# RWKV blocks 1 to 3: the step of the triangular inverse from 16 to 32 rows as TensorE products, and the pieces of the block build dealt anew over the scan's steps and edges

## The chip, the cores and the metric

The kernel runs on one core of a Trainium2 chip. The metric is the time of one execution in device microseconds; the kernel before took 1735.49 us (median of 3 runs, 1735.21 to 1740.81). The engines are TensorE (PE in the rows, its weight loads PEld), VectorE (DVE), ScalarE (ACT), GpSimd (POOL) and SyncE (SP), each with its own instruction stream; they wait for one another through semaphores.

## The reference

Two layers of a hybrid encoder, 512 tokens, width 1024, float32. Of each layer only the RWKV-7 group of the token mixer matters here, 8 heads of 64, in both directions:

```python
def step(state, inp):                      # once for every token, every head
    r_t, w_t, k_t, v_t, kk_t, a_t = inp
    sa = jnp.einsum('bhvk,bhk->bhv', state, -kk_t)
    state = (state * w_t[:, :, None, :]
             + sa[..., None] * (kk_t * a_t)[:, :, None, :]
             + v_t[..., None] * k_t[:, :, None, :])
    y = jnp.einsum('bhvk,bhk->bhv', state, r_t)
    return state, y
...
y_f, k_f = direction(xw_f, xa_f, 0, False)
y_b, k_b = direction(xw_b, xa_b, 1, True)
y = y_f + y_b
```

The rest of a layer is attention in four heads, the projections before and after, and a gated MLP.

## The kernel before

The recurrence is computed in chunks of 64 tokens. A **block** is two heads in both directions, so a layer has RB = 4 blocks, 0 to 3; a block has NCH = 8 chunks, and with two heads and two directions NM = 32 unit lower triangular matrices of 64x64. Inside a chunk the removal terms form such a triangular system, so every block needs the inverses of its 32 matrices. They are built in levels: rows 1 to 7 of each 8x8 piece one after the other on VectorE (`inverse_8`), 8 to 16 on VectorE (`inverse_16_first`, `_second`, `_end`), 16 to 32 on VectorE (`inverse_32_first`, `_mid`, `_second`, `_end`: large broadcast multiplies at line 1669, each followed by a reduction), then a transpose to the layout XD (`inverse_out`, line 1755), and 32 to 64 on TensorE (`level_turn` line 563, `level_low` 572, `level_join` 584) with ScalarE's copies between (lines 1162, 1168, 1175). The diagonal pieces are copied to XT, half by VectorE (`diagonal`, line 1761), half by ScalarE (line 1154).

The scan of a layer is four **rounds**. Round `cur` runs block `cur` through its 8 steps (s = 0 to 7), and, if there is a next block, builds it at the same time (`build`): key and bonus products, the triangle matrices (`rwkv_triangle`, line 539, copied by line 1132), the inverse. It also prepares the decay and rate of the block after that (`early`, lines 525, 1091 to 1118) and finishes the block before (`trail`, `tail_*`). A step is a cycle between engines: TensorE applies the state (line 661), ScalarE copies the right-hand side (1196), TensorE solves with the inverse (680), ScalarE copies the result (1203), TensorE updates the state (690) and the output (698), VectorE scales the state (1772). Around the cycle stand the next chunks' products (623, masked by VectorE in 1766), values (646) and token transposes (636 to 639, copied by 1191). Between two rounds stands the **edge**: the first products and token transposes of the new block, in round 0 the four sums of the attention's output norm (603), in rounds 1 and 2 three dummy matmuls, `keep_clock` (line 556, here six instructions), then the level turn, low and join products, and the first solve. A round thus goes from solve 0 to the next block's solve 0.

The order in every engine's stream is written out by hand: what `rwkv_round` and `level_rest` of an engine issue, in that order. A wait on a semaphore holds all that is behind it on the same engine. `own(steps, instruction, name)` lets an instruction raise its group's semaphore; `at(name, round)` is the value that stands for that instruction in a round, `before` the same in the round before. PS[0] to PS[7] are the eight PSUM banks; bank 5 and 6 serve the triangle, bonus, early and tail products by turns.

## Time and profile before

| | |
|---|---|
| median of 3 runs | 1735.49 us |
| the profiled execution's own time | 1733.67 us |
| its span | 1731.7 us |
| TensorE busy, matmuls | 1587.6 us, 92% |
| VectorE busy | 1005.6 us, 58% |
| ScalarE busy | 741.4 us, 43% |
| layer 0: rounds 0, 1, 2, 3 begin (first solve) | 266.3, 312.1, 361.0, 403.5 us |
| layer 1: the same | 1107.2, 1154.9, 1202.9, 1246.8 us |

The rows below are read from the trace of the profiled execution, whose times count from the start of its span. A matmul in float32 is two instructions here (a transpose is one). The durations of matmuls overlap, since they are pipelined; what counts is the distance from start to start. The clock of TensorE has two levels in the rows, 1.2 and 2.4 GHz; a group that takes 0.45 us at the upper one takes 0.69 at the lower.

### The profile page before, as it was taken

To read this page: it belongs to the slowest core of one execution; us is meant where nothing else is said; L and a number is where in the kernel's file an instruction comes from. 1 tells how busy PE (TensorE), PEld (TensorE's weight loads), DVE (VectorE), ACT (ScalarE), POOL (GpSimd) and SP (SyncE) were. 2 spreads that over 40 slices of the span, in tenths; PEclk is the share of its full clock that TensorE was granted. 3 is DMA by queue.
4 is the path that set the end of the run, shared out by engine and by line. 5 is a ranking of instruction groups with operands and counts; after the bars stand their busy time and mean duration, and the time that the engine had idled before them with its cause. 6 is when DMAs were issued, how large, how long until landed. Compare 5 with 4: busy or idle time off the path is not lost.

```text
span 1731.7 us, 29143 instructions
## 1 busy us (share of the span) xinstructions
PE 1587.6 (92%) x11824; PEld 1176.8 (68%) x11824; DVE 1005.6 (58%) x1525; ACT 741.4 (43%) x1217; POOL 291.8 (17%) x124
## 2 busy tenths in 40 slices
PE   2899998988989999989989999998898999999997
PEld 0667446666768888877757764565666888887885
DVE  6676787885256677744342358778732544444333
ACT  3454556665443322322234555576563333223222
POOL 1233000001312212212213410000012222122220
PEclk8899999998999999999989999989999999999999
DMA  8355011000325555533404210100012222222221
GB/s 316 110 214 196 16 50 39 3 3 2 136 83 194 194 188 183 186 132 111 148 1 145 83 40 1 38 2 3 2 53 95 73 97 97 97 97 73 97 97 73
DMA packets 34657, 163.06 MB, mean 94 GB/s; under 512 B 3840, under 2 KB 4096, under 8 KB 25856
## 3 DMA queue, kind: packets, MB, share of 16 engines
q1 hardware_dynamic: 34560, 161.65, 26.7%
q8 instruction: 75, 1.23, 0.3%
q14 instruction: 22, 0.18, 0.0%
HBM read 159.54 MB, written 2.10 MB: 93 GB/s over the span
## 4 chain that ended last, share of the span: by engine, by line
PE 54%; issue 30%; DVE 6%; ACT 5%; POOL 4%; DMA 1%; POOLq 0%; DVEq 0%; ACTq 0%; SPq 0%
PE bank L509 8%; PE bank L511 8%; PE bank L510 8%; PE bank_pair L509 3%; PE bank_pair L511 3%; PE bank_pair L510 3%; POOL work_parts L2152 2%; PE bank_pair L623 2%; POOL proj_weights_parts L2147 2%; PE bank L680 1%; PE bank L661 1%; PE bank L646 1%; PE bank L869 1%; PE bank L690 1%; PE bank L636 1%
## 5 line engine op out<-in xcount | busy, mean ns | idle before, releaser
L509 PE MATMUL bank<-work_parts,y_mix_parts 128*128 128x512 f32 x792 | 316.8, 400 | 22.0 <-DVE work_parts L1876 10.3
L1889 DVE TENSOR_TENSOR work_parts<-work,y_mix_parts 128x1024 fp32r<-128x1024 f32 x66 | 169.6, 2570 | 254.8 <-ACT y_mix_parts L1048 254.8
L511 PE MATMUL bank<-work_parts 128*128 128x512 f32 x792 | 316.5, 400 | 0.0
L2147 POOL TENSOR_TENSOR proj_weights_parts<-proj_weights,proj_weights_hi_parts 128x1024 fp32r<-128x1024 f32 x54 | 132.6, 2461 | 795.3 <-ACT proj_weights_hi_parts L1044 711.4
L2152 POOL TENSOR_TENSOR work_parts<-work,y_mix_parts 128x1024 fp32r<-128x1024 f32 x66 | 159.1, 2410 | 612.2 <-ACT y_mix_parts L1048 612.2
L1048 ACT ACTIVATE y_mix_parts<-work 128x1024 fp32r<-128x1024 f32 x132 | 133.0, 1054 | 261.6 <-DMA work<-mlp_dram 251.9
L510 PE MATMUL bank<-work_parts,y_mix_parts 128*128 128x512 f32 x528 | 209.2, 396 | 0.0
L509 PEld LDWEIGHTS bank<-work_parts,y_mix_parts 128*128 128x128 f32 x792 | 151.6, 191 | 59.7 <-issue 25.3
L511 PEld LDWEIGHTS bank<-work_parts 128*128 128x128 f32 x792 | 151.2, 191 | 35.9
L509 PE MATMUL bank<-work_parts,proj_weights_hi_parts 128*128 128x512 f32 x272 | 111.9, 411 | 26.7 <-DVE work_parts L1876 24.4
L510 PEld LDWEIGHTS bank<-work_parts,y_mix_parts 128*128 128x128 f32 x528 | 100.1, 190 | 24.2
L511 PE MATMUL bank<-work_parts,proj_weights_parts 128*128 128x512 f32 x272 | 108.3, 398 | 0.0
L510 PE MATMUL bank<-mixer_inputs_parts,y_mix_parts 128*128 (+1 forms) x264 | 106.1, 402 | 0.0
L511 PE MATMUL bank_pair<-work_parts 128*128 128x512 f32 x264 | 105.0, 398 | 0.0
L509 PE MATMUL bank_pair<-work_parts,y_mix_parts 128*128 128x512 f32 x264 | 104.5, 396 | 0.0
L1497 ACT ACTIVATE work<-work 128x512 f32<-128x512 f32 x44 | 27.8, 633 | 156.1 <-DVE work L2087 156.1
L1540 DVE CUSTOM_DVE_ANT_0 work<-work,c_act 128x1024 f32<-128x1024 f32 x64 | 75.6, 1218 | 14.2 <-DMA work<-ada_dram 14.2
L510 PE MATMUL bank<-work_parts,proj_weights_hi_parts 128*128 128x512 f32 x208 | 83.3, 401 | 0.0
L509 PEld LDWEIGHTS bank<-work_parts,proj_weights_hi_parts 128*128 128x128 f32 x272 | 51.9, 191 | 44.4 <-issue 28.9
L509 PE MATMUL bank_pair<-work_parts,proj_weights_hi_parts 128*128 128x512 f32 x160 | 71.5, 447 | 5.1 <-POOL proj_weights_parts L2147 5.1
L510 PE MATMUL bank_pair<-work_parts,y_mix_parts 128*128 128x512 f32 x176 | 69.1, 393 | 0.0
L511 PE MATMUL bank_pair<-work_parts,proj_weights_parts 128*128 128x512 f32 x160 | 64.2, 401 | 0.0
(300 smaller groups left out, 2945.9 us busy)
## 6 DMA issues: line engine op xcount, KB each, us to landing
work<-mlp_dram SPq DMA_DIRECT2D x66, 1024.0 KB, 4.9
work<-ada_dram SPq DMA_DIRECT2D x64, 512.0 KB, 4.8
proj_weights<-tiles_dram SPq DMA_DIRECT2D x57, 512.0 KB, 3.6
x_res<-ada_dram SPq DMA_DIRECT2D x24, 512.0 KB, 5.0
x_res<-x_dram SPq DMA_DIRECT2D x2, 2048.0 KB, 10.6
mixer_inputs<-ada_dram SPq DMA_DIRECT2D x8, 512.0 KB, 17.6
work<-mlaw_dram SPq DMA_DIRECT2D x4, 640.0 KB, 4.6
out_dram<-x_res SPq DMA_DIRECT2D x8, 256.0 KB, 2.2
```

Source lines behind the costliest of these rows:

```text
L509: mm(out, w_hi, x_hi, start=start, stop=False)
L510: mm(out, w_hi, x_lo, start=False, stop=False)
L511: return mm(out, w_lo, x_hi, start=False, stop=stop)
L623: last = mm(PS[3 + e][half, d * P:(d + 1) * P], BK[p][d][rows, s, h, :], ZR[p][d][rows, s, :, :].rearrange("p a t -> p (a t)"), start=True ...
L636: pe.transpose(PS[7][:, d * P:(d + 1) * P], BK[p][d][:, s, :, :].rearrange("p a t -> p (a t)"), ident)
L646: last = mm(corner(PS[0], d, e), GR[s % 3][:, e, d, 0:C], TV[s % 2][:, 1, d, e * C:(e + 1) * C], start=(d == 0), stop=(s == 0), skip_group ...
L1048: F(MW_H[q][:, half], MW_IN[q][:, half], ACT.Identity).then_inc(msp_a.sem, msp_a.one(f"h{half}"))
L1497: F(TH[q], CV[q], ACT.Tanh, scale=0.5).then_inc(up_a.sem, up_a.one(f"th{q}"))
L1540: dve.tensor_tensor_reduce(out=slots[u], in0=slots[u], in1=CACT, scale=0.5, scalar=0.0, op0=ALU.mult, op1=ALU.add, accum_out=dots[:, u:u + ...
L1889: TTT(MW_L[q][:, 1], MW_IN[q][:, 1], plain(MW_H[q][:, 1]), ALU.subtract).then_inc(msp_v.sem, msp_v.one("l1"))
L2147: pool.tensor_tensor(ring_l[s], ring[s], plain(ring_h[s]), ALU.subtract).then_inc(spl_q.sem, spl_q.one(f"t{s}"))
L2152: pool.tensor_tensor(MW_L[q][:, 0], MW_IN[q][:, 0], plain(MW_H[q][:, 0]), ALU.subtract).then_inc(msp_q.sem, msp_q.one("l0"))
```

## The change

For blocks 1 to 3 of each layer (`it % RB` not 0) the step from 16 to 32 rows is done otherwise. VectorE stops at 16 rows: after "x8" it transposes the 16 left columns into X0N (`nat`), and `inverse_out` transposes the whole with the lower left corner zero (`corner_clear` sets it once a layer). TensorE then computes the corners in two products in bank 5, `sixteen_low` in step 6 and `sixteen_join` in step 7, 64 calls each, and ScalarE copies them, T to T16, Z0 and Z1 into XD. Block 0 of a layer keeps the old way.

Around it, work is placed anew. VectorE: keys and bonus of every block in step 0, `inverse_in` in step 1, `inverse_8` in steps 2 and 3, the 16-row step in steps 3 and 4, `inverse_out` in step 5; the edge holds the diagonals, queries and removals in another order. ScalarE: `factor` in step 0, the copy "x22" in step 5 where it was in step 4, no "low", "ra" and "rb" for blocks 1 to 3; `out_norm_log` before the exponentials of the edge; growth, shrink, rate and the level copies interleaved; the diagonals behind the join copies and the triangle last. TensorE: the wait for "x161" and `keep_clock` are gone, the turn waits for Z1, the rate products (`rwkv_early(..., 1)`) are behind the turn, and the triangle's first half is behind the join and the token transposes.

```diff
             def inverse_second(it):
                 act.wait_ge(inv_v.sem, inv_v.at("x8", it))
                 own(inv_a, F(sixteen_of(lower, 528), sixteen_of(upper, 0), ACT.Identity), "x22")
+                if it % RB:
+                    return
                 for name, half in (("ra", upper), ("rb", lower)):
...
-            def keep_clock(it, stage, count):
-                pe.wait_ge(inv_v.sem, inv_v.at(stage, it))
-                for _ in range(count):
-                    mm(PS[1][:, :], ident, scan_mask, start=True, stop=True)
+            def sixteen_low(it, early):
+                pe.wait_ge(nat_v.sem, nat_v.at("nat", later(it)))
+                if early:
+                    pe.wait_ge(ear_a.sem, ear_a.at("W0", it + 1))
+                else:
+                    pe.wait_ge(bon_v.sem, bon_v.at("bon", it))
+                for m in range(NM):
+                    for q in range(2):
+                        rows = slice(32 * q, 32 * q + 32)
+                        last = mm(PS[5][rows, 16 * m:16 * m + 16], LB[rows, m, 0:32], X0N[rows, m, :], start=True, stop=True)
+                own(six_p, last, "T")
+
+            def sixteen_join(it):
+                pe.wait_ge(six_a.sem, six_a.at("T", later(it)))
+                pe.wait_ge(inv_v.sem, inv_v.at("out", it))
+                for m in range(NM):
+                    for q in range(2):
+                        rows = slice(32 * q, 32 * q + 32)
+                        last = mm(PS[5][64 + 32 * q:80 + 32 * q, 16 * m:16 * m + 16], T16[rows, m, :], XD[rows, m, 16:32], start=True, stop=True)
+                own(six_p, last, "Z")
...
             def level_turn(it):
                 pe.wait_ge(inv_v.sem, inv_v.at("out", it))
+                if it % RB:
+                    pe.wait_ge(six_a.sem, six_a.at("Z1", later(it)))
...
@@ level_rest (TensorE)
                 level_low(it)
+                level_join(it)
+                scan_tokens(it, b, 1)
                 if early:
                     rwkv_triangle(it + 1, 0)
-                level_join(it)
-                scan_tokens(it, b, 1)
...
@@ rwkv_round (TensorE)
                     scan_solve(it, s)
+                    if build and s == 6:
+                        sixteen_low(new, early)
+                    if build and s == 7:
+                        sixteen_join(new)
...
                     scan_gram(new, 0)
-                    if early:
-                        rwkv_early(new + 1, nxt + 1, 1)
                     pe.wait_ge(sc_a.sem, sc_a.at(f"SA{NCH - 1}", it))
                     if cur == 0:
                         out_norm_sums(l)
-                    pe.wait_ge(inv_v.sem, inv_v.at("x161", new))
                     scan_tokens(new, nxt, 0)
                     pe.wait_ge(tl_a.sem, tl_a.at("y", it))
                     if cur == 0:
                         pe.wait_ge(on_a.sem, on_a.at("ln", l))
-                    else:
-                        keep_clock(new, "join", 3)
                     level_turn(new)
+                    if early:
+                        pe.wait_ge(six_a.sem, six_a.at("Z1", later(new)))
+                        rwkv_early(new + 1, nxt + 1, 1)
                     level_rest(new, nxt, early)
...
@@ rwkv_round (ScalarE), the steps
                     if build and cur and s == 0:
+                        for d in D2:
+                            factor(new, nxt, d)
                         triangle(new, 1)
-                    if build and s == 1:
-                        inverse_rows(new)
+                    if build and s == 6:
+                        sixteen_low(new)
+                    if build and s == 7:
+                        sixteen_join(new)
...
-                    if build and s == 4:
+                    if build and s == 5:
                         inverse_second(new)
...
@@ rwkv_round (ScalarE), the edge as it is after the change
+                tail_take(it)
+                if cur == 0:
+                    out_norm_log(l)
+                if early:
+                    grown(new + 1, 0)
+                if build:
+                    scan_ring(new, 0)
+                    level_turn(new)
+                if early:
+                    shrunk(new + 1, 0)
+                if build:
+                    level_low(new)
+                if early:
+                    early_rate(new + 1, nxt + 1)
+                    grown(new + 1, 1)
+                if build:
+                    scan_state(new, 0)
+                    level_join(new)
+                    for q in range(2):
+                        diagonal(new, q)
+                if early:
+                    shrunk(new + 1, 1)
+                    triangle(new + 1, 0)
...
@@ inverse_16_end (VectorE)
                 dve.wait_ge(inv_v.sem, inv_v.at("x8", it))
+                if it % RB:
+                    dve.wait_ge(lev_p.sem, lev_p.before("Z1", it))
+                    dve.wait_ge(big_v.sem, big_v.at("clear", it // RB))
+                    settle(dve, "dve")
+                    own(nat_v, dve.transpose(X0N[0:64].rearrange("p m t -> p t m"), XL[0:64, 0:512].rearrange("p (c i) -> p c i", c=16)), "nat")
+                    return
...
@@ rwkv_round (VectorE)
                         if s == 0:
-                            if cur == 0:
-                                for d in D2:
-                                    keys(new, nxt, d)
-                                bonus(new, nxt)
+                            for d in D2:
+                                keys(new, nxt, d)
+                            bonus(new, nxt)
+                        if s == 1:
                             for half in range(2):
                                 inverse_in(new, half)
                             inverse_half(new)
-                        if s == 1:
-                            inverse_8(new, 1, 5)
                         if s == 2:
-                            inverse_8(new, 5, 8)
+                            inverse_8(new, 1, 7)
+                        if s == 3:
+                            inverse_8(new, 7, 8)
                             inverse_16_first(new)
-                        if s == 3:
                             inverse_16_second(new)
-                            inverse_16_end(new)
                         if s == 4:
                             bonus_end(new, nxt)
-                            inverse_32_first(new)
+                            inverse_16_end(new)
                         if s == 5:
-                            inverse_32_mid(new)
-                        if s == 6:
-                            inverse_32_second(new)
+                            inverse_out(new)
...
-                            inverse_32_end(new)
-                            inverse_out(new)
```

## Rows read from the trace of the kernel before

**Rows 1.** The page: busy time, share of the span, instructions of each engine.

```profile
PE 1587.6 (92%) x11824; PEld 1176.8 (68%) x11824; DVE 1005.6 (58%) x1525; ACT 741.4 (43%) x1217; POOL 291.8 (17%) x124
```

**Rows 2.** Timeline of VectorE, layer 0, round 0, step 0 (start, us, line, releaser).

```profile
268.71 0.68 DVE L1640 TENSOR_TENSOR work<-work,mixer_inputs 128x512 f32<-128x512 f32 x1
...
272.74 1.94 DVE L1676 STREAM_TRANSPOSE work<-work 64x512 f32<-64x512 f32 x2
...
275.04 0.29 DVE L1772 TENSOR_TENSOR rstd<-bank,chunk_ends 128x128 f32<-128x128 f32 x1
```

**Rows 3.** Timeline of VectorE, layer 0, round 1, steps 4 to 7.

```profile
333.40 2.28 DVE L1669 TENSOR_TENSOR work<-work 128x2048 f32<-128x2048 f32 x1
...
337.83 2.27 DVE L1731 TENSOR_REDUCE work<-work 128x128 f32<-128x2048 f32 x1
...
341.08 1.82 DVE L1669 TENSOR_TENSOR work<-work 128x512 f32<-128x512 f32 x2
...
347.24 1.78 DVE L1745 TENSOR_REDUCE lane_inverse<-work 128x64 f32<-128x512 f32 x2
...
349.54 2.08 DVE L1755 STREAM_TRANSPOSE work<-lane_inverse 64x1024 f32<-64x1024 f32 x1 [0.26 <-DVE lane_inverse L1747]
```

**Rows 4.** Timeline of TensorE's matmuls, layer 0, rounds 0 to 2 with their edges.

```profile
275.38 0.69 PE L661 MATMUL bank<-rstd,work 64*64 64x64 f32 x8 [3.10 <-DVE rstd L1772]
...
296.03 0.45 PE L680 MATMUL bank<-rstd,work 64*64 64x64 f32 x8 [0.52 <-ACT rstd L1196]
...
303.74 1.09 PE L563 MATMUL bank<-constants,work 32*32 32x32 f32 x32 [0.43 <-ACT mixer_inputs L1303]
...
309.06 1.70 PE L584 MATMUL bank<-work 32*32 32x32 f32 x64 [0.30 <-ACT work L1168]
...
339.27 0.45 PE L680 MATMUL bank<-rstd,work 64*64 64x64 f32 x8 [0.64 <-ACT rstd L1196]
...
342.94 0.45 PE L680 MATMUL bank<-rstd,work 64*64 64x64 f32 x8 [0.21 <-ACT rstd L1196]
...
349.12 0.41 PE L636 MATMUL bank<-constants,work 128*128 128x128 f32 x2 [2.82 <-issue]
...
349.59 4.44 PE L556 MATMUL bank<-constants 128*128 128x512 f32 x6
...
353.96 1.10 PE L563 MATMUL bank<-constants,work 32*32 32x32 f32 x32
...
355.97 1.20 PE L572 MATMUL bank<-work 32*32 32x32 f32 x64
...
357.10 1.22 PE L539 MATMUL bank<-work 64*32 64x64 f32 x64
...
381.24 0.45 PE L661 MATMUL bank<-rstd,work 64*64 64x64 f32 x8
...
388.90 0.45 PE L680 MATMUL bank<-rstd,work 64*64 64x64 f32 x8
...
396.27 1.10 PE L563 MATMUL bank<-constants,work 32*32 32x32 f32 x32
```

**Rows 5.** Timeline of ScalarE, layer 0, the edges of rounds 0 to 2.

```profile
301.66 1.28 ACT L1303 ACT_TABLE_LOAD   x1
...
312.86 0.56 ACT L1203 ACTIVATE work<-bank 64x128 f32<-64x128 f32 x2 [0.88 <-PE bank L680]
...
341.27 1.32 ACT L1097 ACTIVATE work<-work,constants 128x512 f32<-128x512 f32 x2
...
355.72 1.28 ACT L1154 ACTIVATE work<-work 32x512 f32<-32x512 f32 x2
...
358.60 1.06 ACT L1132 ACTIVATE work<-bank 64x512 f32<-64x512 f32 x2
...
361.52 0.56 ACT L1203 ACTIVATE work<-bank 64x128 f32<-64x128 f32 x2 [0.63 <-PE bank L680]
...
386.37 1.28 ACT L1231 ACT_TABLE_LOAD   x1
```

More of the change, by code:

```diff
@@ L1176, in level_join @@
                                  ACT.Identity), f"Z{e}")
-            def level_rest(it, early):
-                for q in range(2):
-                    diagonal(it, q)
-                level_low(it)
-                scan_state(it, 0)
-                if early:
-                    triangle(it + 1, 0)
-                level_join(it)
             def scan_ring(it, s):
@@ L1754, in inverse_out, with corner_clear @@
+                if it % RB:
+                    dve.wait_ge(inv_a.sem, inv_a.at("x22", it))
+                else:
+                    dve.wait_ge(big_v.sem, big_v.at("join", it // RB))
                 settle(dve, "dve")
                 own(inv_v, dve.transpose(XD[0:64].rearrange("p m t -> p t m"), XL[0:64, 0:1024].rearrange("p (c i) -> p i c", c=32)), "out")
+            def corner_clear(it):
+                dve.wait_ge(inv_v.sem, inv_v.at("out", it))
+                own(big_v, dve.memset(square(XL, 16, 16, 16, lower), 0.0), "clear")
@@ L1856, in edge @@
                 if early:
+                    queries(new + 1, nxt + 1, 0)
+                scan_ring(new, 1)
+                if early:
+                    removals(new + 1, nxt + 1, 0)
                     queries(new + 1, nxt + 1, 1)
                     removals(new + 1, nxt + 1, 1)
-                scan_ring(new, 1)
-                if early:
-                    for d in D2:
-                        keys(new + 1, nxt + 1, d)
-                    bonus(new + 1, nxt + 1)
             def out_norm_rows(l):
```

81 lines of the change are left out of this document (43 added, 38 removed).

## The prediction

> **What bounds the kernel now.** I read the page first: TensorE is busy 92% of the span and VectorE 58% [rows 1], so VectorE time counts only where TensorE waits for it. The change touches the RWKV scan alone (two layers, four rounds each, rounds 0 to 2 of which also build the next block), so I then read its timelines, engine by engine, to see which one holds the others where. In steps 1 to 5 TensorE's groups stand edge to edge, 3.1 us a step and 4 to 5 with an extra product, and VectorE fits in between. It holds TensorE at three kinds of place. (a) Round 0, step 0: keys and bonus (268.71 to 272.74) and the input transposes lie ahead of the state product, which comes at 275.04 [rows 2]; TensorE stood 3.10 us and then ran that step at the lower clock (0.69 for a group that is 0.45 at 2.4 GHz) [rows 4]. (b) The end of rounds 1 and 2: the token transposes wait for step "x161" of the inverse, at 349.02 [rows 3], 2.82 us idle; the clock keepers behind it take 4.44 us at 1.2 GHz though "out" is there at 351.6 [rows 3, 4]. (c) The edge, from the level turn (353.96) to ScalarE's copy of the solve of step 0 (361.52): a chain TensorE, ScalarE, TensorE, ScalarE, with little slack on ScalarE [rows 4, 5].
>
> **What goes from VectorE.** Per built block: 2.28 + 2.27 + 1.82 + 1.78 and three small copies, some 8.8 us [rows 3]; one 64x512 transpose comes back, half of the pair of 1.94 [rows 2], 1.0. That is 7.8 us, six times 47 us in all, but only what stood at (a) and (b) is on the path. The corner's clearing (64x256, once a layer) lies beside attention; without that cover it costs 0.3 us.
>
> **The two new products, the size in doubt.** Each is 64 calls of 32x16 by 16 columns, two instructions a call. Nearest rows: line 572, 32 calls at 32 columns in 1.13 us (355.97 to 357.10), 35 ns a call; line 661, 4 calls at 64 columns, 0.45 less the 0.22 that the last one lasts, 58 ns a call; line 539, 32 calls at 64 columns that alternate over two banks, (1.22 - 0.22)/32 = 31 ns [rows 4]. So at 64 columns the calls into two banks overlap, and those into one do not. The new calls all write bank 5: no overlap. Straight down from 58 and 35 to 16 columns gives 24 ns (1.5 us for 64 calls); halving gives 1.13 us; no gain at all under 32 columns gives 2.26 us. No row has weights wider than its columns, as the first product has (32 against 16), so I take 1.8 us for it, and 1.3 us for the second, whose weights are 16 wide: 3.1 us a round, between 2.3 and 4.5. Less than nothing is excluded, it is added work ahead of waits.
>
> The Trainium skill says in TensorEngine Tiling, Gotcha 1, that different row tiles cannot access the same PSUM bank at once. The trace agrees (31 against 58 ns). Had it not held, the two row groups would overlap, the pair would cost some 1.6 us, and the whole sum would come out 9 us lower.
>
> **Steps 5 to 7.** *Product 1* stands in step 6 between solve and update. The update that follows waits for ScalarE's copy of the solve anyway, which hides some 0.5 of the 1.8: the update is 1.3 late. The product's copy to T16 (0.53, half of line 1132's pair) is ahead of the early shift (1.32) on ScalarE, and the step 7 copy R7 already came right behind that one (341.27 to 342.59, solve 7 at 342.94), so solve 6 to solve 7 goes from 3.67 (339.27 to 342.94) to 5.55 [rows 4, 5]: +1.9 in rounds 0 and 1, +1.4 in round 2, which has no early shift. *The copy x22* (0.4) moves ahead of early_decay in step 5: +0.4 in rounds 0 and 1. *Product 2* hides half in the 0.66 us in which TensorE waits for ScalarE in step 7; its two copies (1.1) are ahead of the copy of y, for which the turn waits: the turn comes 3.55 us after solve 7 in rounds 1 and 2. That replaces 11.0 (342.94 to 353.96) and, in round 2, 7.4 (388.90 to 396.27): -7.5 and -3.8. In round 0 the four norm sums (3.7) and the logarithm are behind it, 7.1 for 7.7 (296.03 to 303.74) [rows 4]: -0.6.
>
> **The edge gets longer.** All on the one chain, round 1, turn to copy of solve 0, now 7.56 [rows 4, 5]: the rate product (1.1, two calls of K = 64) now stands between turn and level_low: +1.1. early_rate (1.25) and one growth (0.5) stand between ScalarE's low and join copies; the join products (1.2) hide most: +0.6. The two diagonal copies (1.28) move behind the join copies and the solve waits for them: +1.3. The second shrink and the triangle's copies (0.5 + 1.06) move ahead of the copy of solve 0: +0.9. Sum +3.9, so 11.5. Round 0 goes from 9.1 (303.74 to 312.86) to 11.9, +2.8; in round 2 of these only the diagonals are there, half in the time that ScalarE had over: +0.7. VectorE's edge gives nothing back: the solve waited for ScalarE, not for it.
>
> **Keys and bonus** move from the edge to step 0 in rounds 1 and 2: 4.03 us [rows 2]. Their factors are now made on ScalarE in that step (1.5, behind two copies). Keys end 4.6 and bonus 6.0 us after the copy of solve 0; the state product of step 1 comes at 6.7. Covered by 0.7 us; gone, it costs what it is late. Inverse steps dealt anew: at most 3.8 us of VectorE in a step that lasts 4.0 (step 3, with the bonus product), 3.1 in the others: free.
>
> **Table loads.** Round 0's logarithm now comes before growth and rate, an exponential and a tanh. A load (1.28) stood before the logarithm at 301.66, another at 386.37 ahead of an exponential that follows a logarithm [rows 5]. So two more loads a layer: one in round 0's edge (in the 11.9 above), one in round 1's step 1, where it holds the copy R2: +0.7. In round 2 the same place gains 0.4, from the copy "low" that is gone. The Trainium skill, ScalarE: Activation LUTs, What ACT_TABLE_LOAD costs, puts a switch at 2.66 us with its drain; the rows show 1.28. By the page the two would cost some 5 us more in all, by the rows nothing more.
>
> **Round 0, (a).** inverse_in moves to step 1: the state product of step 1 comes at 272.74 instead of 275.04, TensorE stands 0.7 us instead of 3.1: -2.3, and the step no longer runs at 1.2 GHz: -1.3.
>
> **The clock.** The low stretches in the trace follow idle or thin work: 275.4 after 3.10 us idle, round 0's edge (line 584 at 309.06, 1.70 for what takes 1.20 [rows 4]). Round 1's edge was at 2.4 GHz behind the keepers. Without them and with ScalarE in charge I expect it low; step 0 then takes 1.3 us longer, as between rounds 0 and 1. Bounds: 0 to 1.8.
>
> **Sum**, a layer. Round 0: -3.6 + 0.4 + 1.9 - 0.6 + 2.8 = +0.9. Round 1: +0.7 + 0.4 + 1.9 - 7.5 + 3.9 + 1.3 = +0.7. Round 2: -0.4 + 1.4 - 3.8 + 0.7 = -2.1. Layer: -0.5; both: -1.0 (layer 1 shows the same pattern). The profiled execution took 1733.67 us (span 1731.7 and 2.0 around it), 1.8 under the median 1735.49. 1733.67 - 1.0 = 1732.7, and 1.8 on it: **1734.5**.
>
> **Rivals.** *Faster.* The products cost half of line 572's (1.13 each, 0.84 less a round, six rounds: -5.1) and round 1's edge keeps its clock (-1.3 a layer, -2.6): -8.7 with the sum, 1726.8. For it: array time goes with columns in the rows; against: weights of 32, and edges with waits that let the clock fall. An edge shorter by 1 us each, where ScalarE's order hides more than I have it, does the same: -6. 0.34.
> *Slower.* A call costs 35 ns whatever its columns are: 2.26 for each product, 1.4 more a round, +8.5, with the sum 1743. Place: between solve and update of step 6, between solve 7 and the turn. It decides from a pair of 4.1 us (3.1 + (5.2 + 1.0)/6). The same mechanism is reached through the clock: at 1.2 GHz line 584's 32 calls take some 1.6 us, 51 ns a call, so a pair in a low stretch costs 2.8 us more, and two or three rounds of six are enough. For it: steps 6 and 7 have waits; against: those waits left the clock high in all rounds shown. 0.28.
> *It doesn't do what it says:* VectorE's 47 us go, and the time is moved into ScalarE's edge. That is my forecast itself, within 0.3%: 0.38.
>
> **Numbers.** 0.3% is 5.2 us, about what a measurement of this kernel can tell from no change. Faster 0.34, same 0.38, slower 0.28. The forecast's own range is 1730.3 to 1740.7; with both other cases, 1725 to 1744.
>
> **What would show it.** Right: VectorE's busy time 45 to 48 us less; TensorE no longer idle before step 2 of round 0; no wait at the token transposes; turn to copy of solve 0 of 11 to 12 us in rounds 0 and 1; lines of the two products at 1.8 and 1.3 us; two more table loads a layer. Wrong: products at 1.1 or 2.3 us; steps 6 and 7 at 1.2 GHz; ScalarE idle in the edge; VectorE late for a state product in steps 1 to 5.

## The result and the profile after

The changed kernel is slower: median 1744.81 us (1738.92 to 1752.8, 20 runs) against 1732.72 (1728.13 to 1740.81, 20 runs) of the kernel before. The ratio is 1.0066, with a 95% interval of 1.0051 to 1.0081: 12.1 us slower where 1.0 us faster was forecast, and 0.8 us above the upper end of the range. The profiled execution has a span of 1742.7 us against 1731.7.

Busy time by engine, from the page of the changed kernel (it answers to [rows 1]):

```profile
PE 1602.6 (92%) x13336; PEld 1197.0 (69%) x13336; DVE 972.5 (56%) x1479; ACT 744.3 (43%) x1221; POOL 293.8 (17%) x124
```

VectorE does 33 us less, TensorE 15 us more. The span is longer by less than TensorE's work grew, so the busy shares alone don't tell what happened. The Trainium skill, Perfetto Trace Analysis, Identifying the Most-Contended Engine, says that the share of time in which TensorE is busy with matmuls is a poor measure of how near it is to its bound, since matmuls are pipelined. The profiles agree in so far as both show 92%.

The two scans, first copy of step 0 to the last of step 31, as windows (columns: us, busy time of PE, PEld, DVE, ACT, POOL with instructions, mean granted clock as a share of 2.4 GHz, DMA share, GB/s). Before, layers 0 and 1:

```profile
266.80:433.70 166.90, 145.03 (x2906) 105.47 (x2898) 125.40 (x225) 106.91 (x233) 5.26 (x2) 0.93 0.03 11
1107.70:1276.90 169.20, 147.02 (x2906) 108.27 (x2898) 125.55 (x224) 107.01 (x233) 5.26 (x2) 0.91 0.03 11
```

After:

```profile
269.10:438.90 169.80, 152.45 (x3662) 115.71 (x3652) 104.05 (x200) 108.32 (x235) 5.25 (x2) 0.91 0.03 11
1112.70:1287.60 174.90, 155.36 (x3662) 117.93 (x3653) 103.33 (x200) 108.59 (x236) 5.26 (x2) 0.88 0.03 10
```

The scans are 8.6 us longer; the rest of the span's 11.0 lies ahead of them, in projections that the change leaves alone (the first scan starts anywhere from 264.4 to 271.7 us in the kernels of this study). Read the clock column with the length: 2 x (1 - PEclk) x length is the time at 1.2 GHz. By the trace's clock records it is 23.9 + 30.7 = 54.6 us before and 30.7 + 41.0 = 71.7 us after. Times at 1.2 GHz below are of the two scans of one profiled execution, unless they are said to be of the whole program.

To see where, I cut each round as the prediction does: **A** from the copy of solve 0 to solve 6, **B** solve 6 to solve 7, **C** solve 7 to the level turn, **D** turn to the next copy of solve 0. Each is a difference of two starts in the timelines; both layers, rounds 0 to 2:

| leg | before | after | change | forecast |
|---|---|---|---|---|
| A | 155.0 | 146.7 | -8.3 | -2.4 |
| B | 20.9 | 33.7 | +12.8 | +10.4 |
| C | 50.5 | 38.0 | -12.5 | -23.8 |
| D | 51.0 | 68.7 | +17.7 | +14.8 |
| round 3 | 58.8 | 57.7 | -1.1 | 0 |
| sum | 336.2 | 344.8 | +8.6 | -1.0 |

C misses by most, though its wait is gone. TensorE after, layer 0, ends of rounds 0 and 1 (it answers to [rows 4]):

```profile
275.36 0.45 PE L684 MATMUL bank<-rstd,work 64*64 64x64 f32 x8 [0.81 <-DVE rstd L1832]
...
297.09 0.45 PE L704 MATMUL bank<-rstd,work 64*64 64x64 f32 x8 [0.91 <-ACT rstd L1229]
297.47 1.77 PE L576 MATMUL bank<-work 32*16 32x16 f32 x128
299.17 0.45 PE L722 MATMUL bank<-work 128*64 128x64 f32 x8
...
300.61 4.86 PE L626 MATMUL bank<-mixer_inputs,constants 128*128 128x512 f32 x8
...
306.29 1.11 PE L586 MATMUL bank<-constants,work 32*32 32x32 f32 x32 [0.39 <-issue]
...
344.21 0.45 PE L704 MATMUL bank<-rstd,work 64*64 64x64 f32 x8 [1.08 <-ACT rstd L1229]
344.59 2.20 PE L566 MATMUL bank<-work 32*32 32x16 f32 x128
346.72 0.45 PE L669 MATMUL bank<-work 128*64 128x64 f32 x8
...
347.71 2.08 PE L740 MATMUL bank<-mixer_inputs 128*128 128x512 f32 x2
...
350.79 0.45 PE L704 MATMUL bank<-rstd,work 64*64 64x64 f32 x8
351.16 1.77 PE L576 MATMUL bank<-work 32*16 32x16 f32 x128
...
354.86 1.10 PE L586 MATMUL bank<-constants,work 32*32 32x32 f32 x32 [0.36 <-ACT squares L1243]
...
360.42 1.55 PE L607 MATMUL bank<-work 32*32 32x32 f32 x64 [1.29 <-ACT work L1211]
...
362.94 1.93 PE L544 MATMUL bank<-work 64*32 64x64 f32 x64
```

What to see: the 3.10 us ahead of step 0 are 0.81; the products (L566, L576) are 64 calls each, 2.13 and 1.70 us from their start to the next group's; and behind one of them in each of the two rounds TensorE falls to half speed: behind product 2 in round 0, where part of the norm sums is slow (4.86 us, four calls, 3.70 at 2.4 GHz), and behind product 1 in round 1, where the gate product takes 2.08 (1.13 at 2.4 GHz, in the fence on layer 1 below). No idle time stands directly ahead of the slow rows, but 0.91 and 1.08 us stand ahead of the solves at 297.09 and 344.21. Behind product 2 in round 1 the clock stays high (the turn takes 1.10). The join products and the triangle after 360.42 are slow too (1.93 for what takes 1.22 in [rows 4]).

ScalarE after, same stretch (it answers to [rows 5]):

```profile
306.21 1.28 ACT L1134 ACT_TABLE_LOAD   x1
...
346.84 0.59 ACT L1182 ACTIVATE work<-bank 64x512 f32<-64x512 f32 x1 [1.57 <-PE bank L566]
...
350.46 0.28 ACT L1229 ACTIVATE rstd<-bank 128x128 f32<-128x128 f32 x1 [0.76 <-PE bank L684]
...
359.16 1.20 ACT L1211 ACTIVATE work<-bank 32x512 f32<-32x512 f32 x2 [1.89 <-PE bank L595]
...
363.32 1.26 ACT L1197 ACTIVATE work<-work 32x512 f32<-32x512 f32 x2
...
365.26 1.07 ACT L1158 ACTIVATE work<-bank 64x512 f32<-64x512 f32 x2
366.23 0.55 ACT L1236 ACTIVATE work<-bank 64x128 f32<-64x128 f32 x2
```

The copy of product 1 (346.84) stands ahead of step 7's copies. The diagonals (363.32) come behind the join copies, a shrink and the triangle's copies (365.26) behind them, and ScalarE has no idle time from 360.39 to the copy of solve 0 at 366.23: here its own queue sets the end of D. Turn to copy of solve 0 is 366.23 - 354.86 = 11.37.

Layer 1 has the same round with a different clock:

```profile
1193.14 1.13 PE L740 MATMUL bank<-mixer_inputs 128*128 128x512 f32 x2
...
1195.86 1.71 PE L576 MATMUL bank<-work 32*16 32x16 f32 x123
1199.04 0.22 PE L576 MATMUL bank<-work 32*16 32x16 f32 x5 [1.48 <-issue]
...
1201.19 1.88 PE L586 MATMUL bank<-constants,work 32*32 32x32 f32 x32 [0.34 <-ACT squares L1243]
...
1206.70 1.92 PE L595 MATMUL bank<-work 32*32 32x32 f32 x64
```

Here the low stretch starts at 1200.7, before the turn and behind a gap of 1.48 us in product 2 that the trace doesn't explain, and D is 14.69 instead of 11.37: the same instructions, 3.3 us for the clock alone.

### The profile page after: what moved, and what is told of

The parts are those of the page before. It is cut to its first block, busy times and chain, and to the rows that moved or that the text cites. A ratio compares the mean times of both kernels' runs of the same rounds, so it can differ in the third digit from the quotient of the medians.

```text
span 1742.7 us, 32173 instructions
## 1 busy us (share of the span) xinstructions
PE 1602.6 (92%) x13336; PEld 1197.0 (69%) x13336; DVE 972.5 (56%) x1479; ACT 744.3 (43%) x1221; POOL 293.8 (17%) x124
## 4 chain that ended last, share of the span: by engine, by line
PE 52%; issue 29%; ACT 7%; DVE 6%; POOL 4%; DMA 1%; POOLq 0%; ACTq 0%; DVEq 0%; SPq 0%
PE bank L514 8%; PE bank L516 8%; PE bank L515 8%; PE bank_pair L514 3%; PE bank_pair L516 3%; PE bank_pair L515 3%; POOL work_parts L2203 2%; POOL proj_weights_parts L2198 2%; PE bank_pair L646 1%; PE bank L704 1%; PE bank L895 1%; PE bank L928 1%; PE bank L805 1%; PE bank L929 1%; PE bank L669 1%
## 5 line engine op out<-in xcount | busy, mean ns | idle before, releaser
L514 PE MATMUL bank<-work_parts,proj_weights_hi_parts 128*128 128x512 f32 x272 | 111.7, 411 | 26.1 <-DVE work_parts L1926 23.7
```

The lines of the kernel that those rows point to most:

```text
L514: mm(out, w_hi, x_hi, start=start, stop=False)
```

## The experiments

Ratios are to the kernel before, measured beside each. Edits are against the changed kernel unless the label says "before".

**Theory:** the two products cost more than sized, by their length and by the clock that falls after such thin calls, and the new order on ScalarE costs the rest. **Rivals:** the bank that both row groups write; the keepers' absence alone; the length alone. Ratios and times rest on 6 to 12 executions of each kernel, the legs and rows on one profiled execution of it.

### Products as two wide calls each

```diff
-                for m in range(NM):
-                    for q in range(2):
-                        rows = slice(32 * q, 32 * q + 32)
-                        last = mm(PS[5][rows, 16 * m:16 * m + 16], LB[rows, m, 0:32], X0N[rows, m, :], ...)
+                for q in range(2):
+                    rows = slice(32 * q, 32 * q + 32)
+                    last = mm(PS[5][rows, :], ident[rows, 64:96], X0N[rows].rearrange("p m t -> p (m t)"), ...)
```

(and the same for the second, with `ident[rows, 64:80]`)

> The changed kernel, but each of the two products of blocks 1 to 3 is two calls of 512 columns with zero weights instead of 64 calls of 16 columns (the lower left 16x16 corners of the inverses are left zero). Each takes some 0.9 us and not 2.2 and 1.8, and it is wide work. Theory A (the products' length and, with it, the clock that falls behind such thin work make the loss): 2.2 us less a round, six rounds, 13 us, and fewer stretches at 1.2 GHz in the edges, 3 to 8 us more: from 1.0066 to about 0.994. Theory B (ScalarE's longer edge makes the loss, the products lie beside its waits): only the part before the update of step 6 shows, some 1 us a round, 6 us: about 1.003, and the stretches at 1.2 GHz stay.

0.9892 (0.9867 to 0.9916), 1713.62 us against 1733.57. Scans 320.3 us, of which 44.4 at 1.2 GHz; B falls from 33.7 to 25.6, C from 38.0 to 27.1, D only from 68.7 to 65.8. So the change with short wide stand-ins for its products is 20 us faster than the kernel before, and the real products take more than that back. It doesn't say whether by their length or by the clock.

### Wide calls of the same length

```diff
-                for m in range(NM):
-                    for q in range(2):
-                        rows = slice(32 * q, 32 * q + 32)
-                        last = mm(PS[5][rows, 16 * m:16 * m + 16], LB[rows, m, 0:32], X0N[rows, m, :], ...)
+                for q in range(2):
+                    rows = slice(32 * q, 32 * q + 32)
+                    for n in range(3 - q):
+                        last = mm(PS[5][rows, :], ident[rows, 64:96], X0N[rows].rearrange("p m t -> p (m t)"), ...)
```

(the second: two calls for each q)

> The changed kernel with the products replaced by wide calls with zero weights that last about as long as they did: five calls of 512 columns (2.2 us at 2.4 GHz) for the first, four (1.7 us) for the second; the lower left 16x16 corners are left zero. The wide pair of the first run was 1.8 us a round shorter than the thin one and gained 30 us on the changed kernel, 11 of which its length explains (six rounds). Theory A1 (thin calls let the clock fall, which costs the rest): at the same length and wide, the stretches at 1.2 GHz in the scans fall from 72 to 45 us or less and 10 to 18 us come back: 0.996 to 1.001. Theory A2 (only the length counts): 1.006 to 1.008, as the changed kernel.

0.9998 (0.9979 to 1.0017), 1735.67 us. Timeline of TensorE, round 0, steps 6 and 7, then the two scans' windows:

```profile
292.65 2.79 PE L566 MATMUL bank<-work,constants 32*32 32x512 f32 x10
...
298.41 1.90 PE L576 MATMUL bank<-work,constants 32*16 32x512 f32 x8
...
301.22 3.70 PE L626 MATMUL bank<-mixer_inputs,constants 128*128 128x512 f32 x8
```

```profile
269.40:436.30 166.90, 148.09 (x2950) 102.97 (x2942) 103.97 (x201) 108.00 (x235) 5.26 (x2) 0.95 0.03 11
1112.00:1280.40 168.40, 149.48 (x2948) 104.31 (x2940) 103.22 (x200) 107.97 (x235) 5.26 (x2) 0.94 0.03 11
```

TensorE is occupied as long as by the real products, even 0.7 us a round longer, and the loss against before is gone: the norm sums behind are at 3.70, the scans have 37.5 us at 1.2 GHz instead of 71.7 (54.6 in the kernel before). Against the changed kernel B is 2.3 us longer, C 5.7 shorter (1.5 of it the gap in layer 1, which is missing here), D 3.2 shorter and the rest 2.9 shorter. C in round 0 is 7.71 in both layers (9.20 and 10.88 in the changed kernel), D in round 1 is 11.36 in both (11.37 and 14.69). From here to the first experiment, 15.1 us of the scans, is in the main the length. Two reservations: the stand-ins multiply by zero weights, so calls of this shape with real data weren't tried; and they leave less time at 1.2 GHz than even the kernel before has, so they also do something of what the keepers did there.

### Two banks

```diff
-                        last = mm(PS[5][rows, 16 * m:16 * m + 16], ...)
+                        last = mm(PS[5 + 2 * q][rows, 16 * m:16 * m + 16], ...)
```

(both products; the copies read both banks, that of the first in two pieces; the first product also waits for bank 7, and the tokens for the last copy of the second)

> The changed kernel with the two row groups of each product writing to banks 5 and 7 instead of both to 5; ScalarE copies T in two pieces (0.5 us more), and the token transposes of the new block wait for the copy Z1. If the calls are held by their common bank (as 58 against 31 ns a call in the rows of line 661 and 539), the two products fall from 2.2 and 1.8 us to some 1.1 and 0.9, less 0.5 for the copy: 1.5 us a round, 9 us, 1.0066 to about 1.001. If loading the 32 weights or the issue holds them, they stay, and the copy costs 3 us: 1.008.

1.0105 (1.008 to 1.013), 1752.01 us. The rows that settle it:

```profile
294.76 2.20 PE L567 MATMUL bank<-work 32*32 32x16 f32 x128
...
301.03 1.89 PE L577 MATMUL bank<-work 32*16 32x16 f32 x128
```

2.20 and 1.89 where one bank gives 2.20 and 1.77: not shorter. The bank isn't what spaces these calls. Its B is 5.1 us longer than the changed kernel's, with the extra copy and the added waits in it, and 92.2 us are at 1.2 GHz; what each adds to the loss was not parted.

### Thin calls added to the kernel before

```diff
+                    if build and s == 6:
...
+                        for m in range(NM):
+                            for q in range(2):
+                                rows = slice(32 * q, 32 * q + 32)
+                                mm(PS[5][rows, 16 * m:16 * m + 16], LB[rows, m, 0:32], LB[rows, m, 0:16], ...)
+                    if build and s == 7:
+                        for m in range(NM):
+                            for q in range(2):
+                                rows = slice(32 * q, 32 * q + 32)
+                                mm(PS[5][64 + 32 * q:80 + 32 * q, 16 * m:16 * m + 16], LB[rows, m, 0:16], LB[rows, m, 16:32], ...)
```

(against the kernel before; the first group keeps the changed kernel's wait for its bank)

> The kernel before with 64 thin calls in step 6 and 64 in step 7 of rounds 0 to 2, of the products' shapes, whose results nobody reads; VectorE, ScalarE and the edges as they were. They lengthen solve 6 to solve 7 by 1.3 us a round (8 us) and, in round 0, the way to the turn by 0.9; in rounds 1 and 2 the turn waits for VectorE anyway, which takes back up to the whole of that: by length alone 3 to 5 us, 1.002 to 1.003. If thin calls let the clock fall wherever they are: more than 65 us at 1.2 GHz in the scans instead of 55, and 1.005 to 1.009.

1.0078 (1.0047 to 1.0109), 1747.26 us. The windows:

```profile
267.70:440.90 173.20, 156.97 (x3674) 118.02 (x3666) 126.25 (x224) 107.02 (x233) 5.26 (x2) 0.92 0.03 10
1110.50:1291.50 181.00, 164.99 (x3674) 122.85 (x3666) 125.93 (x224) 107.29 (x234) 5.25 (x2) 0.87 0.03 10
```

75.1 us at 1.2 GHz instead of 54.6, with nothing else moved: VectorE still does its share, the keepers still run. So thin calls alone lower the clock. They don't do it alone as far as the changed kernel: of the whole program, by the mean of every execution's granted clock, 144.3 us are at 1.2 GHz here, 130.2 in the kernel before beside it and 159.5 in the changed kernel. Nor does the run part length from clock. The scans are 18.1 us longer, B 12.6 and C 6.6; in the rounds whose steps 6 and 7 stay at 2.4 GHz, B is 4.41 for 3.15 and 5.24 for 3.6 to 3.7, which makes 8.9 us of length in B alone, where the expectation had 8 and let C take much of it back.

### The kernel before without its keepers

```diff
                     if cur == 0:
                         pe.wait_ge(on_a.sem, on_a.at("ln", l))
-                    else:
-                        keep_clock(new, "join", 3)
                     level_turn(new)
```

> The kernel before without its three dummy calls between the token transposes and the level turn in rounds 1 and 2, nothing else. They took 4.44 and 2.74 us and ended 2.3 and 0.7 us after the transpose they stood beside. If the clock that they keep is worth less than that: the turn comes up to 3 us a layer sooner, 0.998 to 0.999. If it is worth more, the edges of rounds 1 and 2 run at 1.2 GHz (1.3 to 2 us each): 1.001 to 1.002. For the change it says what leaving them out costs by itself.

1.0031 (1.0011 to 1.0051), 1739.58 us. The windows, and TensorE in the edge of round 1:

```profile
264.80:436.00 171.20, 147.02 (x2896) 110.52 (x2886) 126.18 (x225) 107.29 (x234) 5.26 (x2) 0.86 0.03 10
1107.50:1279.50 172.00, 147.59 (x2896) 111.04 (x2886) 125.64 (x225) 107.24 (x233) 5.26 (x2) 0.86 0.03 10
```

```profile
350.92 1.86 PE L563 MATMUL bank<-constants,work 32*32 32x32 f32 x32 [1.97 <-DVE work L1753]
...
354.39 1.92 PE L572 MATMUL bank<-work 32*32 32x32 f32 x64
```

95.6 us at 1.2 GHz, yet only 0.3% slower. In round 1 of layer 0 C falls by 2.2 us and D rises by 3.6. In the other edges of rounds 1 and 2, where the keepers ran at 2.4 GHz, C falls by 0.5 to 0.6 only and D rises by 2.6 to 3.0. Over both layers C is 4.0 us shorter, D 12.7 longer, the scans 7.0. So 41 us more at 1.2 GHz cost 7.0: the time at 1.2 GHz is no price by itself, it counts by what stands in it. As a term by itself the keepers' absence is some half of the loss (0.31% of 0.66%, with wide intervals). Whether it is as much in the changed kernel isn't shown: no run has the real products and the keepers together. There D differs from that of the wide calls of the same length, a kernel without keepers too, in one edge of six only (14.69 for 11.36), and that kernel ends level with before.

### Inputs later, in the kernel before

```diff
-                            for half in range(2):
-                                inverse_in(new, half)
-                            inverse_half(new)
+                            if cur:
+                                for half in range(2):
+                                    inverse_in(new, half)
+                                inverse_half(new)
```

(in round 0 the same calls stand in step 1)

> The kernel before with one part of the change alone: in round 0 the input transposes of the inverse and the half copy stand in step 1 behind the state product, not in step 0. The wait of 3.10 us before step 2 falls to 0.7 and the step runs at 2.4 GHz (in the changed kernel the part gains 3.2 and 4.2 us in round 0), but without the products VectorE has 8 us more to do in that round and was idle for 4.5 only: 1 to 3 us a layer stay at the turn, 0.997 to 0.999. If VectorE is the bound of the whole round, nothing stays: 1.000.

1.0002 (0.9985 to 1.0019), 1735.28 us. ScalarE's first row of step 1, round 0:

```profile
275.21 0.41 ACT L1141 ACTIVATE work<-work 64x256 f32<-64x256 f32 x1 [4.57 <-DVE work L1676]
275.65 0.28 ACT L1196 ACTIVATE rstd<-bank 128x128 f32<-128x128 f32 x1
```

The state product of step 1 no longer waits long, but ScalarE now stands 4.57 us for the transposes, with the copy that the next solve needs queued behind: leg A of round 0 is 27.3 us (26.1 and 27.0 before). The changed kernel has no such copy ahead of the solve's in that step, and makes A 22.9. So moving the inputs alone gains nothing; the gain in round 0 needs the rest of the new order too.

### ScalarE's order: diagonals before the level copies

```diff
                 if build:
+                    for q in range(2):
+                        diagonal(new, q)
                     level_low(new)
...
                     level_join(new)
-                    for q in range(2):
-                        diagonal(new, q)
```

> The changed kernel with one thing undone: ScalarE's two diagonal copies (1.26 us) stand ahead of its low copies again, where it waits for the low product. Theory B (ScalarE's chain in the edge sets the time): the time from turn to copy of solve 0 falls by 1.2 us in rounds 1 and 2 and by 0.5 in round 0, six edges, 6 us: 1.0066 to about 1.003. Theory A (products and clock): the same or 2 us.

1.0051 (1.0032 to 1.0069), 1742.21 us. In the edge of round 2, layer 1, D is 8.63 instead of 9.69. In rounds 0 and 1 of layer 0 it stays at 11.5 and 11.4: the triangle products (L544, 1.93 us at 1.2 GHz) are now last, and ScalarE waits for them with its triangle copies, which stand ahead of the copy of solve 0:

```profile
363.79 1.07 ACT L1158 ACTIVATE work<-bank 64x512 f32<-64x512 f32 x2 [1.09 <-PE bank L544]
```

The step of the prediction that charged +1.3 to the diagonals had the right work but not the next wait.

### ScalarE's order: the product's copy behind the tail

```diff
                     if build and s == 6:
                         sixteen_low(new)
```

(moved behind the tail's scale and the early shift of step 6)

> The changed kernel with ScalarE's copy to T16 at the end of its step 6, behind the tail's scale and the early shift, which it now holds up for 1.57 us. If that order makes the solve of step 7 late (TensorE waits 0.9 to 1.1 us for the copy R7 in rounds 0 and 1): solve 6 to solve 7 falls by 0.9 us in four rounds, nothing is lost in step 7, 3.6 us: 1.0045, and a little more if the clock likes the shorter wait. If the clock alone sets these steps: 1.0066 within 0.002.

1.0042 (1.0018 to 1.0065), 1738.01 us. B is 0.1 to 0.5 us shorter, not 0.9, in five of six rounds (round 0 4.66 and 5.06 for 5.17 and 5.45, round 1 of layer 1 5.24 for 5.69, round 2 5.24 for 5.38); in round 1 of layer 0, with a low stretch and a gap of 1.12 us inside product 1 (351.50), it is 8.06 for 6.57. The profiled execution took 1745.35 us, 7 above the median. The intervals of this, the one above and the changed kernel itself (1.0051 to 1.0081) overlap, so neither edit alone is shown to help.

### Wide fillers

```diff
                 level_low(it)
+                mm(PS[7][:, :], ident, scan_mask, start=True, stop=True)
                 level_join(it)
...
+                    if build and s == 7:
+                        mm(PS[7][:, :], ident, scan_mask, start=True, stop=True)
                     scan_solve(it, s)
```

> The changed kernel with one dummy call of 512 columns (two instructions, 0.45 us at 2.4 GHz) ahead of the solve of step 7 and one behind the low product, both in places where TensorE waits for ScalarE. If the clock that falls in steps 7 and the edges is a main part of the loss and idle time is its cause, the stretches at 1.2 GHz get fewer and 4 to 8 us come back: 1.002 to 1.004. If not, the time stays at 1.0066 or gets worse by up to 2 us.

1.004 (1.0018 to 1.0062), 1741.29 us. The clock is better, 44.4 us at 1.2 GHz, and D is 3.6 us shorter over the six edges; but B is 6.9 us longer, since the filler of step 7 stands ahead of a solve for which everybody waits. What the clock gives back, the filler takes. The ratio is below the changed kernel's 1.0066, but the intervals overlap.

### Three and four repairs together

```diff
                 level_low(it)
+                mm(PS[7][:, :], ident, scan_mask, start=True, stop=True)
                 level_join(it)
```

(with both edits of ScalarE's order)

> The changed kernel with three repairs at once: the copy to T16 last in ScalarE's step 6, the diagonals ahead of the low copies, and one dummy call of 512 columns (0.9 us) behind the low product, where TensorE waits 1.29 us for ScalarE. The first alone gave 1.0042, the second 1.0051, fillers at two places 1.004. If these causes are separate: 1.0066 - 0.0024 - 0.0015 - 0.0026, about 1.000. If they all act through the same stretches at 1.2 GHz, that is less: 1.002 to 1.004.

0.9983 (0.9961 to 1.0006), 1729.37 us against 1732.63. The windows:

```profile
268.40:433.70 165.30, 150.83 (x3670) 112.56 (x3662) 103.08 (x201) 108.68 (x235) 5.28 (x2) 0.95 0.03 11
1105.20:1273.40 168.20, 153.36 (x3670) 114.15 (x3661) 103.06 (x201) 108.74 (x235) 5.14 (x2) 0.93 0.03 10
```

D is 59.5 us where the changed kernel has 68.7, and 41.0 us are at 1.2 GHz. With x22 also put back behind the early decay:

> The kernel with the three repairs (0.9983) and a fourth: ScalarE's copy x22 in step 5 stands behind the decay's tanh, not ahead of it, where it makes the copy R6 0.4 us late in rounds 0 and 1. Copy of solve 0 to solve 6 falls by 0.4 us in four rounds, 1.6 us: 0.997 to 0.998, if the transpose to XD that waits for it still comes before the second product. If that transpose is late, nothing or a loss of 1 us. It also tells whether the repaired kernel is faster than both: the interval of the three repairs still reached 1.0006.

0.9984 (0.9962 to 1.0007), 1731.79 us against 1734.03. Both are faster than the changed kernel by 0.8%, and neither can be told from the kernel before. The fourth repair did nothing: A is 26.3 us in round 1 with it and without it (26.30 and 26.29), so the 0.4 us that the prediction charged to x22 isn't there.

### A wide call ahead of each product as well

```diff
+                mm(PS[5][0:32, :], ident[0:32, 0:32], scan_mask[0:32], start=True, stop=True)
                 for m in range(NM):
                     for q in range(2):
```

(on top of the three repairs; at the second product with `PS[5][64:96, :]`)

> The same with one wide dummy call of 32 rows and 512 columns (0.5 us) ahead of each of the two thin products. If a little wide work beside the thin calls is enough to keep the clock (wide calls in their place did it at the same length: 0.9998, 38 us at 1.2 GHz instead of 72), the stretches fall to 45 us or less, 6 to 8 us come back for some 4 us of length: 0.997 to 0.999. If the thin calls let it fall all the same, it is slower than the kernel with the three repairs by 0.002.

1.0148 (1.0106 to 1.019), 1760.95 us. The windows:

```profile
271.70:456.00 184.30, 172.21 (x3682) 125.34 (x3674) 103.30 (x201) 109.54 (x236) 5.26 (x2) 0.84 0.03 10
1128.10:1316.30 188.20, 176.06 (x3682) 127.31 (x3674) 103.24 (x201) 109.51 (x236) 5.25 (x2) 0.82 0.03 10
```

A clear miss. 126.3 us at 1.2 GHz, more than in any other kernel here (the profiled execution was the slowest of six, 1773.18 us; but by the mean of all six the whole program has 189.0 us there, too, and the kernel before 130.2), from wide calls on 32 rows that were to hold the clock; a 128-row call behind level_low helped in the experiment before. B is 10.5 us longer than with the three repairs, C 12.5, D 15.9. The calls themselves take little of it: from their start to the rest of the thin calls behind them it is 0.88 us (294.97 to 295.85) and 1.71 us (301.53 to 303.24) in round 0, some 15 us in six rounds, of 38.9 by which the scans are longer. Most of the rest goes with the clock. Why it fell so far wasn't settled: the calls use one of four row groups and also shift what follows, and no run parts the two.

## Why the prediction failed

**Right.** The idle time in round 0 went: A is 3.2 and 4.2 us shorter there, forecast -3.2. The token transposes wait for nothing. D is 11.37 in round 1 of layer 0 (14.69 in layer 1, with the low clock) and 11.62 in round 0, forecast 11.5 and 11.9; the sum's +14.8 for the edges stands in the run whose steps 6 and 7 kept the clock (65.5 - 51.0 = +14.5 in "same length"). That is in part luck: round 2 grew by 1.9 and 1.6 us there where 0.7 was forecast (the solve waits 1.50 us for the diagonals), and layer 1's edges had been longer than layer 0's before (10.04 and 8.22 for 9.12 and 7.56), which took about as much off. Two more table loads a layer are there, eight for six in each scan, at 1.28 us (306.21).

**Wrong by size: VectorE.** Its busy time fell by 33 us over the span, not 45 to 48. In the scans it is 250.95 to 207.38, 43.6 less; of the rest, 7.9 came back ahead of the first scan (190.2 to 198.2 us busy), for a reason that the rows don't give. It changes nothing in the sum.

**Wrong by size: the two products.** Taken at 1.8 and 1.3, measured 2.13 and 1.70: +0.7 a round, 4.4 us in six. The failed step is the reading of "31 against 58 ns" as two banks against one. Two banks changed nothing. What the rows have in common is the width of the weights: 32-wide weights give 33 ns a call here with 16 moving columns, and 31 with 64 (line 539, [rows 4]) and 35 with 32 (line 572); 16-wide weights give 27, 64-wide ones 58. So halving the moving columns brought nothing, and halving the weights a little. That the weights set the spacing is read from these rows; no kernel changed their width alone. The prediction cited the Trainium skill, TensorEngine Tiling, Gotcha 1, as agreeing with 31 against 58 ns; for these calls the experiment shows no cost of a shared bank, and that citation misled. The Trainium skill, TensorE: Matmul & The Clock Gate, LDWEIGHTS, says that the time of a load of weights goes by their columns and not by their rows; the rows agree in direction (31 ns with 64 rows and 33 with 32, at 32 columns), but 27, 33 and 58 ns for 16, 32 and 64 columns are not in proportion. Had I gone by it, line 572's 35 ns would have been the price of the first product, 2.26 us, the slower rival's for that one; it took 2.13.

**Wrong by size: C.** The turn comes 4.07 us after solve 7 in rounds 1 and 2, not 3.55, 0.4 of it the longer product 2: +0.5 in three places; in the fourth (layer 1, round 1) it is 5.72, with the gap of 1.48 us. In round 0 it is 9.20 and 10.88 for 7.1, of which 1.5 and 3.2 are the clock (7.71 in "same length"). And "layer 1 shows the same pattern" doesn't hold. Line 556 before:

```profile
L556 PE MATMUL bank<-constants x24: 592/592/1061, 349.6 to 1238.9; 128*128 128x512 f32 x24
```

The keepers ran low (1061 ns at the most) only in layer 0, round 1, where C was 11.02; in layer 1 they ran at 592 ns and C was 9.32. So 1.7 us of the gain existed once, not twice.

**Wrong in kind: the clock.** This is the step that failed. The prediction let the clock fall in one place, round 1's edge, for 1.3 us a layer, and gave as the only argument against more that steps 6 and 7 had been at 2.4 GHz in all rounds shown. But the change puts into those very steps two groups of 64 thin calls. Between solve 6 and the turn a low stretch begins in one of six rounds before (at the keepers, behind 2.82 us of idle time), in four of six in the changed kernel, in five of six with the thin calls added to the kernel before, and in none with wide calls of the same length. What stands in these stretches is slow: norm sums 4.86 for 3.70, gate product 2.08 for 1.13, and in layer 1 the whole edge, 14.69 for 11.37. Against the wide calls of the same length, C, D and the rest are 5.7, 3.2 and 2.9 us longer, 11.8 in all, or 9.4 net of the 2.3 that their longer calls put into B; 1.5 of it is the gap of layer 1 and not the clock. The scans missed the forecast by 9.6.

Two runs carry this. The same time in wide calls gives the loss back (1.0066 to 0.9998, 71.7 to 37.5 us low), and the thin calls in the kernel before bring a lower clock (75.1 us) and, with their length, a loss of the same size (1.0078). All executions on record agree, not only the profiled ones: by their granted clocks the whole program has 130 to 132 us at 1.2 GHz before, 159.5 in the changed kernel and 124.8 with the wide calls. Left out of the sum was also what the keepers' absence does to D: the run without them has D 12.7 us longer and C 4.0 shorter, 0.3% in all, and 164.4 us low in the whole program. How the changed kernel's low time divides between the thin calls and the missing keepers isn't shown, since wide calls in the products' place can do the work of both.

**The sum once more.** With the clock of wide calls, the change would have ended at no difference, which was the forecast. There A gained 10 us for the 2.4 that I had; 5.2 of the 8 between are what I charged to round 1's first steps (+0.7, +0.4, +1.3), where it came out level. Round 3 gave 2.0 more, and products and C took 10 back. Errors of 10 us thus hid each other, which is luck, and the clock was left. The slower rival's 1743 us is close to the measured 1744.81, but not by its own account: it wanted 2.26 us for each product, or a pair in a low stretch at 2.8 us more, and was to decide from a pair of 4.1 us. The pair took 3.83, and the one product that ran wholly at 1.2 GHz took 1.97 us from its start to the next group's, for 1.70:

```profile
1141.61 2.04 PE L576 MATMUL bank<-work 32*16 32x16 f32 x128
1143.58 0.69 PE L722 MATMUL bank<-work 128*64 128x64 f32 x8
```

What got slow was what stands behind the products.

**Open.** Why a wide call on 32 rows ahead of each thin group does harm where one on 128 rows behind the low product does not; the share of the keepers; the gaps inside the thin groups; and the differences between single profiled executions in where a low stretch starts (layer 0 and layer 1 of one execution differ, as 11.37 and 14.69 show), so that a low time of one execution is good only to some us.

## What to carry to other kernels

Work that moved here from VectorE to TensorE as many small products was paid twice: by a spacing that didn't shrink with the moving columns, and by the clock of what ran behind it. Size such work by a row whose weights have the same width, and ask of each new thin group what runs behind it. A step that removes a wait at the end of a chain is worth only what the engine next in line doesn't take back. Here two repairs of ScalarE's order and one wide call, none of them shown to help alone, together gave back 0.8%.

## What the runs showed of the hardware

- **Spacing.** 128 instructions (64 calls) in 2.13 us with 32-wide weights, 1.70 us with 16-wide: 17 and 13 ns from one start to the next. The Trainium skill, TensorE: Matmul & The Clock Gate, Back-to-back issue gap, puts the least at about 25 ns; the rows are below it by instruction, and above it by call (33 and 27 ns). At 1.2 GHz the 16-wide group took 1.97 us (1141.61 to 1143.58), 16% more and not twice as much.
- **Clock.** TensorE was without idle time from 344.21 to 347.71 us, most of it in thin calls and 1.08 us of idle time ahead of it, and the gate product at 347.71 ran at half speed (2.08 for 1.13).
- **Table loads.** A switch shows 1.28 us and no gap ahead of the next activation (306.21 to 307.50). The Trainium skill, ScalarE: Activation LUTs, What ACT_TABLE_LOAD costs, has about 1.28 for the load, which the trace bears out, and 2.66 with a drain, of which no idle time is seen here.
- **A gap of 1.48 us** after 123 of the 128 instructions of product 2 in layer 1, round 1 (1199.04), put down to "issue": nothing in the trace explains it, and it is the only one inside a product in this execution. It isn't alone in the case: six of the other eight kernels with thin groups show gaps of 0.4 to 2.1 us inside them (2.07 at 404.12 in "the product's copy behind the tail", 1.96 at 1197.90 in "diagonals before the level copies"), and the two with wide calls in their place show none.
